# A decoder block on eight cores: v made as rows in the first phase and loaded by key block, reciprocals of the softmax sums through scratch, projections dealt over three slots

## The diff under test

The v projection leaves the attention loop. In the first phase v is now computed with the tokens on the partitions (x as the stationary side, the weights moving), copied into rows of 192 columns that already hold the ones (or the halo mask), and stored to scratch `vs` for all six pairs. The attention loop loads each pattern's v from there, one DMA per pattern and pair, straight into vaug in the layout that pv reads. So the v transposes and their copies are gone. ScalarE's exp(-ln) is replaced: GpSimd's queue brings the 4096 sums of a pair as 128 x 32 through scratch, VectorE takes one reciprocal, and the results go back through scratch and are broadcast into 64 + 64 partitions. The eight q and k projections of the next pair are cut into 3 + 3 + 2 matmuls over three slots each. The gate's steps are spread evenly over the groups of the first phase, hnT is copied by VectorE alone, the v and k copies go to ScalarE, and the casts of w_ff1 move into the first phase.

```diff
-    PJ = [(2, t) for t in range(4)] + [(kk, t) for t in range(4) for kk in (1, 0)]
+    PJ = [(kk, t) for t in range(4) for kk in (1, 0)]
...
+    def slot_parts(P, k):
+        parts = []
+        if P < 11:
+            c0, c1 = ((0, 3), (3, 6), (6, 8))[k % 3]
+            parts.append((("pj", P + 1) + PJ[k // 3], c0, c1))
...
+    SCALE_AT = {(P, 8 + e if P == 11 else 8 + 2 * e): e for P in range(1, 12) for e in range(8)}
+    RDN_SLOT = 6
...
+        def load_values(P, pi):
+            s, p = divmod(P, 6)
+            d = PATTERNS[pi]
+            if P >= 1:
+                sp.wait_ge(pv_mm, 24 * (P - 1) + 8 * (pi + 1))
+            lo = s * 2048 + FIRST_BLOCK[d] * 128 * d
+            src = vs[p, lo:s * 2048 + 4096, :]
+            if d == 1:
+                sp.dma_start(out=vaug[pi][:], in_=src.rearrange("(b i) c -> i b c", i=128)).then_inc(va_in[pi], 16)
+            else:
+                sp.dma_start(out=vaug[pi][:].rearrange("p (b r) c -> p b (r c)", r=d),
+                             in_=src.rearrange("(b i r) c -> i b (r c)", i=128, r=d)).then_inc(va_in[pi], 16)
...
+        def fetch_sums(Q):
+            gp.wait_ge(acc_done, (Q + 1) * 24)
+            gp.dma_start(out=dens[0:1, :].rearrange("o (a n) -> o a n", a=16), in_=acc[Q % 2][64:65, 0, :].rearrange("o (a n) -> o a n", a=16)).then_inc(den_out, 16)
+            gp.dma_start(out=dens[1:2, :].rearrange("o (a n) -> o a n", a=16), in_=acc[Q % 2][0:1, 1, :].rearrange("o (a n) -> o a n", a=16)).then_inc(den_out, 16)
+        def fetch_dense(Q):
+            gp.wait_ge(den_out, 32 * (Q + 1))
+            gp.dma_start(out=dn[:], in_=dens[:, :].rearrange("h (x j) -> (h x) j", j=32)).then_inc(dn_in, 16)
+        def store_reciprocals(Q):
+            gp.wait_ge(rdn_done, Q + 1)
+            if Q >= 1:
+                gp.wait_ge(attn_done, 8 * Q)
+            gp.dma_start(out=recs[:, :].rearrange("h (x j) -> (h x) j", j=32), in_=rdn[:]).then_inc(recs_out, 16)
+        def broadcast_reciprocals(Q):
+            gp.wait_ge(recs_out, 16 * (Q + 1))
+            for hh in range(2):
+                gp.dma_start(out=rec[64 * hh:64 * hh + 64, :], in_=recs[hh:hh + 1, :].broadcast_to([64, 2048])).then_inc(rec_in, 16)
...
         for P in range(12):
+            if P >= 1:
+                fetch_sums(P - 1)
+                fetch_dense(P - 1)
+            if P + 2 < 12:
+                load_weights(P + 2)
             if 1 <= P < 11:
-                load_weights(P + 1)
                 load_bias(P + 1)
+            if P >= 1:
+                store_reciprocals(P - 1)
+                broadcast_reciprocals(P - 1)
             if P < 8:
-                for i in range(3 * P, 3 * P + 3):
-                    gp.wait_ge(bias_done, P * 24 + 10 + 5 * (i % 3))
...
+                for i in range(2 * P, 2 * P + 2):
+                    gp.wait_ge(bias_done, P * 24 + 12 + 8 * (i % 2))
+                    cast_w2(i)
...
+        def kv(k):
+            N = KV_IX[k]
+            bk = 1 + N % 3
+            if N >= 3:
+                pe.wait_ge(kv_done, N - 2)
+            if k[0] == "k":
...
+            else:
+                what, a, h = k
+                pe.wait_ge(hnT_done, a + 1)
+                if N == 0:
+                    pe.wait_ge(wv_in, 96)
+                x = x_dst(a)
+                q0, q1 = (0, 4) if h == 0 else (4, 6)
+                for c in range(8):
+                    m = pe.matmul(ps[:, bk, 0:(q1 - q0) * 128].rearrange("p (q n) -> p q n", n=128), lhsT=x[:, c, :], rhs=wkv[:, 1, q0:q1, c, :],
+                                  start=c == 0, stop=c == 7)
+            m.then_inc(kv_mm, 1)
...
-        def recip(P, ch, hh):
...
-            act.activation(out=den, in_=den, func=AF.Ln).then_inc(lnd_done, 1)
...
-            act.activation(out=rec[nps, :], in_=den, func=AF.Exp, scale=-1.0).then_inc(rec_done, 1)
...
+        def reciprocals(P):
+            v.wait_ge(dn_in, 16 * (P + 1))
+            v.reciprocal(out=rdn[:], in_=dn[:]).then_inc(rdn_done, 1)
         def scale_attn(P, ch, hh):
-            if ch == 0 and hh == 0 and P >= 1:
-                v.wait_ge(att_out, 16 * P)
+            if ch == 0 and hh == 0:
+                v.wait_ge(rec_in, 32 * (P + 1))
+                if P >= 1:
+                    v.wait_ge(att_out, 16 * P)
...
         for n, (P, k) in enumerate(SLOTS):
...
+            if P >= 1 and k == RDN_SLOT:
+                reciprocals(P - 1)
             if (P, k) in SCALE_AT:
                 scale_attn(P - 1, SCALE_AT[(P, k)] // 2, SCALE_AT[(P, k)] % 2)
```

More of the change, by code:

```diff
@@ L146, in build_program @@
     base3 = top[0]
[L148 to L159, removed]
@@ L160, in build_program @@
-    rec = place("rec", [128, 512], F32)
-    P2 = [place("P2_%d" % i, [128, 2, 512], BF16) for i in range(4)]
[L162 to L169, removed]
+    kT, qT, wt = [None, None], [None, None], [None, None]
@@ L170, in build_program @@
+    wqk = [place("wqk%d" % i, [128, 2, 8, 128], BF16) for i in range(2)]
+    P2 = [place("P2_%d" % i, [128, 2, 512], BF16) for i in range(4)]
+    kT[0] = place("kT0", [128, 4096], BF16)
+    qT[0] = place("qT0", [128, 2048], BF16)
+    wt[0] = place("wt0", [128, 2, 3, 256], BF16)
+    base4 = base3 + 32768
     assert top[0] <= base4
     top[0] = base4
-    guz = [place("guz%d" % i, [128, 4, 512], F32) for i in range(2)]
-    mb = place("mb", [128, 4, 256], F32)
+    kT[1] = place("kT1", [128, 4096], BF16)
@@ new lines, in build_program @@
+    qT[1] = place("qT1", [128, 2048], BF16)
+    wt[1] = place("wt1", [128, 2, 3, 256], BF16)
+    base_va = top[0]
+    vaug = [place("vaug%d" % i, [128, KEY_BLOCKS[d], 192], BF16) for i, d in enumerate(PATTERNS)]
+    base_acc1 = top[0]
+    acc = [None, place("acc1", [128, 2, 2048], F32)]
+    rec = place("rec", [128, 2048], F32)
+    base_att = top[0]
+    att = place("att", [128, 2048], BF16)
+    base5 = top[0]
+    acc[0] = place("acc0", [128, 2, 2048], F32)
+    rl = [place("rl%d" % i, [128, 512], F32) for i in range(2)]
@@ new lines, in build_program @@
+    base6 = top[0]
+    sq = place("sq", [128, 8, 512], BF16)
+    gfbc = place("gfbc", [128, 1024], F32)
+    junkc = place("junkc", [128, 512], BF16)
+    assert top[0] <= 229344
+    top[0] = base3
+    xt = [place("xt%d" % i, [128, 1024], F32) for i in range(NXT)]
+    xs = [place("xs%d" % i, [128, 1024], BF16) for i in range(3)]
+    junkx = place("junkx", [128, 1024], BF16)
+    g1bc = place("g1bc", [128, 1024], F32)
+    assert top[0] <= base4
+    top[0] = base4
+    guz = [None, place("guz1", [128, 4, 512], F32)]
@@ L174, in build_program @@
+    hst = [place("hst%d" % i, [128, 3, 512], BF16) for i in range(2)]
+    wsT = place("wsT", [128, 4, 128], BF16)
     assert top[0] <= base_va
-    top[0] = base4 + 16384
+    top[0] = base_va
+    wuz = place("wuz", [128, 8, 512], BF16)
+    hnTh = [place("hnTh0", [128, 8, 512], BF16), None]
+    bb = place("bb", [128, 256], F32)
     wsf = place("wsf", [128, 4, 128], F32)
     tri = place("tri", [128, 128], F32)
-    assert top[0] <= base_va
-    top[0] = base_va
-    hnTh = place("hnTh", [128, 8, 2048], BF16)
@@ L192, in build_program @@
+    top[0] = base_acc1
+    hnTh[1] = place("hnTh1", [128, 8, 512], BF16)
+    vst = [place("vst%d" % i, [128, 6, 192], BF16) for i in range(5)]
+    mb = place("mb", [128, 4, 256], F32)
+    assert top[0] <= base_att
+    top[0] = base_att
+    wkv = place("wkv", [128, 2, 6, 8, 128], BF16)
+    assert top[0] <= base6
+    top[0] = base6
+    guz[0] = place("guz0", [128, 4, 512], F32)
     zn = place("zn", [128, 4, 256], BF16)
@@ L233, in build_program @@
     W1b = [place("W1b%d" % i, [128, 8, 512], BF16) for i in (0, 1)] + W1b + W1x
-    rl = [place("rl%d" % i, [128, 512], F32) for i in range(2)]
-    sq = place("sq", [128, 8, 512], BF16)
-    assert top[0] <= 229344
+    assert top[0] <= base5 + 16384
     def sem(name):
@@ L243, in build_program @@
     gconst_in = [sem("gconst_in%d" % i) for i in range(5)]
-    xt_in = [sem("xt_in%d" % i) for i in range(4)]
+    xt_in = [sem("xt_in%d" % i) for i in range(NXT)]
     ss_done, rs_done, xs_done, xtr_done = sem("ss_done"), sem("rs_done"), sem("xs_done"), sem("xtr_done")
[L246 to L250, removed]
+    hnT_done = sem("hnT_done")
+    wuz_in, wv_in, wk_in = sem("wuz_in"), sem("wv_in"), sem("wk_in")
+    kv_mm, kv_done = sem("kv_mm"), sem("kv_done")
+    kh_out = [sem("kh_out%d" % i) for i in range(2)]
+    vst_ones = sem("vst_ones")
+    vs_out = [sem("vs_out%d" % i) for i in range(5)]
     wsT_done, rows_mm, rows_done, bb_done, ones1_done = sem("wsT_done"), sem("rows_mm"), sem("rows_done"), sem("bb_done"), sem("ones1_done")
@@ L290, in x_dst, with token0, kv_items, vst_use @@
         kind, r = group(a // 4)
[L291 to L297, removed]
+        i = a % 4
+        if kind == 2:
+            return hnTh[r % 2][:, :, i * 128:(i + 1) * 128]
+        kb = r * 4 + i
+        return (hnT0, hnT1)[kind][:, :, kb * 128:(kb + 1) * 128]
+    def token0(a):
+        kind, r = group(a // 4)
```

(236 more changed lines are left out.)

425 lines of the change are left out of this document (141 added, 284 removed).

## What the kernel has to compute

```python
hn = rms_norm(h, norm1_g)                     # tokens x 1024
proj = hn @ w_in                              # q, k, v: 12 heads of 64 each; u, z: 4 groups of 64
attn = mixture_of_dilations(q, k, v, slopes)  # for (128, 1), (512, 4), (2048, 16):
    # query t sees keys t, t-d, ..., t-window; weights exp(score) * alibi;
    # out = sum over the three patterns of P @ v, divided by the sum of all the weights
gmlp = chunked_spatial_gating(u, z, ...)      # chunks of 128 tokens
mixed = concat([rms_norm(attn, ga), rms_norm(gmlp, gg)])
h = h + mixed @ w_out
h = h + square(relu(rms_norm(h, g2) @ w_ff1)) @ w_ff2
return rms_norm(h, final_norm_g)
```

## The kernel as it stood

| | |
|---|---|
| time, median of 3 runs | 1937.95 us (1937.21 to 2076.6) |
| the profiled execution | 1917.63 us |
| its span, slowest core | 1916.6 us (cores 1904.9 to 1916.6) |
| TensorE busy | 1760.4 us, 92% |
| VectorE busy | 910.0 us, 47% |
| ScalarE busy | 913.5 us, 48% |
| GpSimd busy | 426.1 us, 22% |
| bytes moved by the DMA engines | 278.72 MB, mean 145 GB/s |

### Its profile

How to read it: one execution, slowest core, us unless ns; L and a number is a source line. 1 busy time by engine, 2 the same in 40 slices (tenths; PEclk the granted TensorE clock), 3 DMA queues, 4 the chain that set the end, 5 groups by cost and what they waited for, 6 DMA issues and landing times.

```text
span 1916.6 us, 35156 instructions; the slowest of 8 cores (1904.9 to 1916.6 us)
## 1 busy us (share of the span) xinstructions
PE 1760.4 (92%) x12096; PEld 932.2 (49%) x12096; DVE 910.0 (47%) x1262; ACT 913.5 (48%) x1569; POOL 426.1 (22%) x355
## 2 busy tenths in 40 slices
PE   3778797899999988987899999999999999999997
PEld 2344344556666655654444444444444444444443
DVE  4677744778888878897322303214023031240102
ACT  4665534689999997965422303213223032131221
POOL 0212340000000001011323413314234133142330
PEclk9899998999999998999999999999999999999998
DMA  8545316777555562122555264345542653555333
GB/s 220 148 150 161 105 49 131 126 138 144 115 105 101 136 153 81 43 111 77 188 180 173 110 231 165 136 180 212 197 166 99 231 187 126 186 195 187 132 126 116
DMA packets 72779, 278.72 MB, mean 145 GB/s; under 512 B 7840, under 2 KB 20512, under 8 KB 62752
## 3 DMA queue, kind: packets, MB, share of 16 engines
q1 hardware_dynamic: 67104, 241.30, 36.0%
q0 software_dynamic: 5504, 35.16, 12.4%
HBM read 273.85 MB, written 54.53 MB: 171 GB/s over the span
## 4 chain that ended last, share of the span: by engine, by line
PE 80%; DMA 6%; ACT 5%; DVE 4%; issue 4%; DVEq 0%; ACTq 0%; POOL 0%; SPq 0%; POOLq 0%
PE ps L989 23%; PE ps L906 23%; PE ps L859 12%; PE ps L956 5%; PE ps L886 5%; PE ps L932 4%; PE ps L815 3%; DMA xt<-x_own 2%; PE ps L869 2%; DMA wqkv<-w_qkv 2%; ACT P L1127 2%; PE ps L800 1%; DMA vT<-kvh 1%; DVE xs L1260 1%; PE ps L892 1%
## 5 line engine op out<-in xcount | busy, mean ns | idle before, releaser
L989 PE MATMUL ps<-W2b,aT 128*128 128x512 bf16 x2048 | 443.3, 379 | 0.0
L906 PE MATMUL ps<-hn2T,W1b 128*128 128x512 bf16 x1984 | 440.4, 379 | 0.0
L703 POOL TENSOR_TENSOR aT<-rl 128x512 bf16<-128x512 f32 x256 | 274.0, 1081 | 532.3 <-ACT rl L1175 532.1
L989 PEld LDWEIGHTS ps<-W2b,aT 128*128 128x128 bf16 x2048 | 200.4, 98 | 241.6
L906 PEld LDWEIGHTS ps<-hn2T,W1b 128*128 128x128 bf16 x1984 | 193.5, 98 | 231.6 <-issue 1.4
L1127 ACT ACTIVATE P<-ps 128x1024 bf16<-128x1024 f32 x288 | 278.6, 1021 | 51.3 <-PE ps L932 50.4
L1438 DVE TENSOR_TENSOR h<-h,ps 128x512 f32<-128x512 f32 x64 | 44.0, 687 | 509.6 <-PE ps L989 509.6
L859 PE MATMUL ps<-hnT,wqkv 128*128 128x512 bf16 x1152 | 277.9, 386 | 5.7 <-DMA wqkv<-w_qkv 5.4
L1175 ACT ACTIVATE rl<-ps 128x512 f32<-128x512 f32 x256 | 151.3, 597 | 274.6 <-PE ps L906 233.6
L1181 ACT ACTIVATE junkc<-h 128x512 bf16<-128x512 f32 x64 | 40.3, 630 | 403.1 <-DVE h L1438 396.1
L1397 DVE TENSOR_TENSOR P<-P,wt 128x1024 bf16<-128x1024 bf16 x288 | 193.9, 690 | 67.2 <-ACT P L1127 65.8
(11 more groups left out here) (95 smaller groups left out, 1501.5 us busy)
## 6 DMA issues: line engine op xcount, KB each, us to landing
W2b<-w2s SPq DMA_DIRECT2D x128, 512.0 KB, 6.5
W1b<-w1s SPq DMA_DIRECT2D x62, 1024.0 KB, 8.5
xt<-x_own SPq DMA_DIRECT2D x32, 512.0 KB, 6.9
h<-x_res SPq DMA_DIRECT2D x32, 512.0 KB, 7.4
out<-ot SPq DMA_DIRECT2D x32, 512.0 KB, 5.6
wqkv<-w_qkv POOLq DMA_DIRECT2D x12, 768.0 KB, 10.2
xt<-x_halo SPq DMA_DIRECT2D x16, 512.0 KB, 5.5
w1s<-w_ff POOLq DMA_DIRECT2D x8, 1024.0 KB, 12.1
```

The costliest lines, as they stand in the source:

```text
L703: gp.tensor_tensor(out=aT[:, f, :], in0=rl[n % 2][:], in1=rl[n % 2][:], op=ALU.mult).then_inc(aT_done, 1)
L906: m = pe.matmul(ps[:, bk, :], lhsT=W1b[w1_buf(n)][:, c, cc * 128:(cc + 1) * 128], rhs=hn2T[T % 2][:, c, :], start=c == 0, stop=c == 7)
L989: m = pe.matmul(ps[:, blk, :], lhsT=aT[:, f, blk * 128:(blk + 1) * 128], rhs=W2b[n % NW2][:, cc, :], start=g == 0 and cc == 0, stop=g == 7 ...
```

## Expected

It took TensorE to bound the attention loop before, VectorE after, and no engine to be full in the first phase. 1938 - 95 + 35 + 85 gave 1963 us, set to 1945 for overlap, range 1875 to 1985.

## Measured

The kernel now needs 3.4% more time.

The kernel took 2002.98 us (median of 4 runs, lowest 1995.27) against 1937.58 us for the kernel before, timed beside it: a ratio of 1.034, 95% interval 1.0289 to 1.0391. It is slower.

What follows compares the result with a forecast made beforehand.

Steps and rivals of the forecast that it cites:

- the loop loses TensorE's work and that VectorE becomes the limit: Attention loop: TensorE's need falls from about 44 to about 31 us a pair; VectorE then limits at about 36.5 us.
- The forecast gain: Attention loop: 7.5 us a pair, about 80 us over eleven pairs, and perhaps 15 more in the first pairs.
- VectorE would wait in order for the reciprocals: Attention loop: VectorE waits for the broadcast reciprocals two slots, some 3 us, after making them.
- a stall near 8 us a pair, about 85 us in all: Attention loop: VectorE's wait for the broadcast reciprocals, from 11 us of transfers begun some 3 us before the use.
- The way from the reciprocal to the first scaling: Attention loop: a store at 2.6 us, then two broadcasts writing 1 MB at 8.5 us, 11 us in all.
- Part of the stall should overlap: Attention loop: some of VectorE's stall is hidden, so the forecast is 1945 us where the sum is 1963.
- The first phase was forecast 35 us longer: First phase: the moved v projection, about 90 us; idle time and a higher clock take up more than half.

## Review

### Why the prediction was wrong

The main cause of the slowdown is the wait of VectorE for the reciprocals' way through scratch: 126 us of waiting for the broadcast and 21 us for the sums, means over the cores, in an attention loop of 635 us. With that wait taken away, and all transfers left in place, the loop fell to 498.5 us and the kernel to 1868.49 us, a ratio of 0.9675 to the kernel before in place of 1.034; the division was left out and the reciprocal taken six slots later in that run. With the reciprocals put back on ScalarE and v by rows kept, the kernel took 1923.15 us, a ratio of 0.9972. No run that keeps the division had a median below 1917.89 us, so 1868.49 us tells what the wait costs and is not yet a kernel to use.

The forecast was 1945 us, range 1875 to 1985; 2002.98 us was measured. Point by point:

- That the loop loses TensorE's work and that VectorE becomes the limit was right. The forecast gain was 95 us, with a pair at about 36.5 us. Without the wait the loop took 100 us less than before. On the slowest core of that run VectorE was 95.28 us of 100 busy between 600 and 700 us with 156 instructions, of which a pair has 57: a pair took 36.5 us. But the size of the gain came out in part by luck. The casts of w_ff1 had left the loop, which the sum did not count, and they cost 29 and 36 us in two other forms of the loop when they were put back there; what they would cost the loop without the wait was not measured.
- That VectorE would wait in order for the reciprocals was right, and it was even the largest term taken back. **The step that failed is its size: "a stall near 8 us a pair, about 85 us in all".** It measured 147 us, of which 126 for the broadcast, 12.6 us in each of ten pairs. The way from the reciprocal to the first scaling was put at 11 us and took a mean of 15.0 (12.0 to 19.8). The two broadcasts were priced well: 8.5 us, and 8.0 passed from the issue of the first to the scaling. The store was not: it was priced from one of the first phase that took 2.6 us, and the store of the reciprocals, 16 KB, took 5.6 by its median. The work that hides part of the way was put at 3 us for two slots and was 2.4. And the way in was not counted at all: the sums need two transfers, 6.1 and 2.2 us by their medians, and VectorE waited 21 us for them.
- "Part of the stall should overlap" took 18 us off the sum of 1963 us and had no row behind it. Next to none did: with the wait taken away (4.9 us for the sums stayed) the loop was 136 us shorter. TensorE, 71.42 us of 100 busy beside the wait, was granted a clock of 0.86.
- The first phase was forecast 35 us longer and was 37.3 longer, but for another reason. With the casts of w_ff1 put back into the loop the first exp came at 307.6 us, 8 us later than before, though all the moved v matmuls, 94.9 us of TensorE in the kernel after, were there. Idle time, a higher clock (1.00 in place of 0.95 on core 2) and the other edits of that phase, which no run separates, took nearly all of them, where the forecast left 35 us. The casts made the other 29 us, and leaving the loop gave them back there.

So the sum held one term that was too small by 62 us, a discount without ground, and two terms whose sizes were right in part by chance. The loop's own gain was real, and it went into a wait that the change itself made.

The Trainium skill, page "DMA: Bandwidth & Descriptors", section "Rules for kernel authors", says to issue a DMA early, compute, and wait on its semaphore late. The trace agrees: with two slots between the reciprocal and its use VectorE waited 126 us, and with six slots between them a mean of 72. The same page of the Trainium skill, section "Anatomy of one DMA — SWDGE (gpsimd) path", gives a fixed cost of about 2.0 us a transfer; by an estimate from that page, four in a row would be 8 us, and some 10 us with the broadcast's bytes. The trace does not agree: one pair in mid-loop on the slowest core took 23.4 us for them (8.52 + 4.74 + 3.52 + 6.66), with loads of weights and of v issued in the same stretch; the measurement decides.

### What to carry to other kernels

A result that goes out to memory and comes back has a length that is the sum of its transfers, at the landing times of that stage, not at the best ones. Before it is put in place of work on an engine with time to spare, count the slots that it needs and see whether the engine that uses it has that much other work in front of the use: an engine that works in order makes everything behind the use wait too. And a shorter stage proves nothing about work moved out of it: here the casts moved 29 us between two stages, and the total showed no measurable difference.

### What the runs showed of the hardware that was not expected

- Small transfers were slow in a busy stage (medians on the slowest core): 8 KB of sums took 6.1 us and 16 KB of reciprocals 5.6 us, nearly as much as the 512 KB of a broadcast (6.5 us). The other 16 KB transfer, of the sums into 128 partitions, took 2.2 us.
- Pieces six times as large did not make the stores of v land sooner (8.2 against 7.5 us), while taking the casts of w_ff1 out of the stage did (3.3 us).
- The granted clock, a mean of its two levels of 1.2 and 2.4 GHz, went with the work: 0.86 where TensorE was 71.42 us of 100 busy, 1.00 where it was 94.53 us busy with the wait gone.
